# A hybrid decoder step: every second piece of pages multiplied in plain float32, and another opening of the input projection

## The chip, the cores and the metric

The kernel runs on one core of a Trainium2 chip. The metric is device time of one execution in microseconds (us); lower is better. The core has a matrix engine (TensorE, PE in the profile; its weight loads are listed as PEld), VectorE (DVE), ScalarE (ACT), GpSimd (POOL) and SyncE (SP), which here only issues transfers. Each engine works through its own list of instructions in order and waits on semaphores that others raise.

## What is computed

One layer of a decoder with two parallel groups of heads, for 512 prompt positions and 8 x 8 sampled positions (T = 576 columns), model width 2048:

```python
x -> rms_norm -> one input projection, split by columns into
     u, o, z, i/f gates          (mLSTM group: 4 heads x 256)
     q, kv (6 x 4 x 64), gates, az   (sparse attention group: 16 heads x 64, 4 KV heads)
# sparse attention of a sampled position over 4096 past positions in pages of 128:
seg = past rows in segments of 16
per = einsum(seg, w1)                 # "compress", first layer: what the pieces below multiply
hid = per[:-1, 0] + per[1:, 1] + bias
out = einsum(silu(hid), w2)           # compressed keys and values
# outputs of both groups, each with its SiLU gate -> one output projection -> residual -> gated embedding
```

All inputs are float32. Products that are to keep float32 accuracy are made in one of two ways. **Split**: an operand x is held as high part (x rounded to the reduced format `fp32r`, by ScalarE) and low part (x minus the high part, by VectorE), and TensorE makes three products, high x high, low x high and high x low. **Plain**: one float32 matmul, with no work on the other engines.

## The kernel before

Four phases follow each other: `project_in` (0 to about 670 us), the mLSTM heads (to 890), `attend_prompt` (to 1187), then `attend_samples` and `project_out`.

**project_in** computes the input projection column block by column block. A block of 128 columns is an *item* (`ITEMS`, line 102): a kind (`u`, `o`, `z`, `az`, `q`, ...) and a number. The first four items (`N0 = 4`, "plain" items, eight units of 8 x 6 matmuls) are made while the rest is still being prepared; then 20 pairs of items follow, each by seven products instead of eight (units `("pair", p, i)`, sums and differences of weight blocks and of x blocks, the latter called t1 to t4 and "mixed"); nine items close. For each unit ScalarE rounds the weights (`high(q)`, line 478) and VectorE subtracts (`low(q)`, line 653). What an item needs after its product is listed in `first` and `second`: `o`, `z` and `az` items pass through a sigmoid (three ScalarE steps, lines 487 to 489, and for `z` and `az` a VectorE product, line 798); a `u` item is only stored.

In the opening ScalarE rounds x, then for each of the 16 tiles of x takes squares (line 582) and scales the tile in place (line 566). POOL adds up the squares (line 933), TensorE sums them over the partitions (`token_squares`, line 378, called inside the third plain item), and ScalarE makes the factor `rstd` of it, without which no item can be evacuated. POOL also makes the difference t4 (line 935). The order of each engine's work is written out by hand.

**attend_prompt** has 64 steps d (`duos`: a pair of heads, one of two key sets, one of four blocks of queries). The main work of a step on TensorE: scores of step d+2 (line 1888), two *pieces* of pages (line 1788), the transposes of step d (line 1905; 2, 4, 6 or 8 by block of queries), and after each fourth step the products with the values (line 1921). On ScalarE, step d is: exponential (line 2019), every second step `hidden_split` (lines 1800 and 1801, which empties the accumulator of a finished half unit), the copy of the transposes of step d-1 (line 1980), and `pages_high` for the two pieces of step d+1 (line 1767). VectorE follows with `pages_low` (line 1773).

A *unit* is eight pages, multiplied in eight pieces; four steps use up a unit, and two units fit into the buffer `comp`. SyncE loads unit u when unit u-2 is used up:

```python
def load_unit(sp, B, a, u, numbers=None):
    if u >= 2:
        sp.wait_ge(B.h_done, 2 * (u - 1))
    if numbers is None:
        numbers = page_numbers(sp, B, a, u)
    for i, page in enumerate(numbers):
        sp.dma_start(B.comp[:, (u % 2) * UP + i, :], a["pages"][bass.ds(page, 1), :, 0:CH].rearrange("x p c -> p (x c)")).then_inc(
            B.comp_in[u % 2], 16)
```

(`page_numbers` reads the eight page numbers into registers.) The first `pages_high` of a unit waits until the unit's eight transfers have landed. There is one accumulator `pH`, so the first piece of a half unit waits for `hidden_split` of the half unit before. Sixteen pieces are multiplied ahead of the steps; `attend_prompt` multiplies units 0 to 17, the others are multiplied in `attend_samples` by plain matmuls (line 1742).

Of the kernel before, what the change touches and what calls it, by code (L numbers as in the profile page):

```python
# [96 lines left out]
class Buffers:  # L97
# [59 lines left out]
def project_in(nc, B, a, o):  # L157
# [7 lines left out]
    with Semaphores(nc) as sem, ExitStack() as ctx:  # L165
# [38 lines left out]
        prescaled, t_made, t4_made, t_high, t_low = (sem(n) for n in ("prescaled", "t_made", "t4_made", "t_high", "t_low"))  # L204
# [16 lines left out]
        def _(sp):  # L221
            def load(loads, i):
                if i >= len(loads):
                    return
                m, slot, free = loads[i]
                if free > 0:
                    sp.wait_ge(wlo_done, free)
                elif slot == 4:
                    sp.wait_ge(t_low, 2)
                    sp.wait_ge(t4_made, 1)  # L230
                sp.dma_start(raw[slot], a["w_in"][m]).then_inc(w_in[slot], 16)
# [111 lines left out]
        def _(pe):  # L343
# [37 lines left out]
            def plain(q, j, h):  # L381
# [65 lines left out]
        def _(act):  # L447
# [131 lines left out]
            for k in range(KD):  # L579
# [10 lines left out]
            s_.activation(rstd[:], rstd[:], ACT.Exp, scale=-0.5).then_inc(rs_ready, 1)  # L590
            high(7)
            first(0)
# [5 lines left out]
            for p in range(NPAIR):  # L598
                q, ja = PLAIN + 7 * p, first_of(p)
                high(q + 2)  # L600
                first(ja - 2 if p >= 1 else 1)
                keep(p, 0, kept1, ja - 1)
                high(q + 3)
                keep(p, 1, kept5, ja)
                if p == 0:
                    act.wait_ge(t4_made, 1)
                    s_.activation(mixed_hi[:, 2], t4, ACT.Copy).then_inc(t_high, 1)
                high(q + 4)
                first(ja - 1 if p >= 1 else 2)
                high(q + 5)  # L610
                if p == 0:
                    first(3)
# [24 lines left out]
        def _(dve):  # L637
# [196 lines left out]
            low(3)  # L834
            dve.wait_ge(small_in, 16 * SMALL)
            step(v.tensor_scalar(B.qnw[:], B.qnw[:], SCALE, None, ALU.mult))
            low(4)
            dve.wait_ge(prescaled, HK)
# [4 lines left out]
            low(6)  # L843
            dve.wait_ge(rs_ready, 1)
            evacuate(0)
            low(7)
            dve.wait_ge(t_made, 1)
            v.tensor_tensor(t2, t2, t1, ALU.subtract).then_inc(t_made, 1)
            mix_low(mixed_lo[:, 0], t1, mixed_hi[:, 0], 1)
            first(0)  # L850
# [7 lines left out]
            for p in range(NPAIR):  # L858
# [8 lines left out]
                first(ja - 2 if p >= 1 else 1)  # L867
                if p == 0:
                    mix_low(mixed_lo[:, 1], t3, mixed_hi[:, 1], 2)
                low(q + 4)  # L870
                if p == 0:
                    mix_low(mixed_lo[:, 2], t4, mixed_hi[:, 2], 4)
                low(q + 5)
                inner(p)
                if p == 0:
                    first(2)
                first(ja - 1)
                if p >= 1:
                    second(ja - 2)
# [34 lines left out]
        def _(pool):  # L914
# [841 lines left out]
def pages_high(nc, act, B, piece):  # L1756

    half_unit, y = divmod(piece, 4)
    u, x = divmod(half_unit, 2)
    if x + y == 0:  # L1760
        act.wait_ge(B.comp_in[u % 2], 16 * UP * (u // 2 + 1))
    if half_unit >= 1:
        if y == 3:
            act.wait_ge(B.h_done, half_unit)
        else:
            act.wait_ge(B.piece_done, 3 * (half_unit - 1) + y + 1)
    nc.scalar.activation(B.page_hi[y].rearrange("p k n c -> p n k c"), part_of(B.comp, piece), ACT.Copy).then_inc(B.page_high, 1)  # L1767


def pages_low(nc, dve, B, piece):  # L1770

    dve.wait_ge(B.page_high, piece + 1)
    nc.vector.tensor_tensor(part_of(B.comp_lo, piece), part_of(B.comp, piece), B.page_hi[piece % 4].bitcast(F32).rearrange("p k n c -> p n k c"),  # L1773
# [3 lines left out]
def hidden_pieces(nc, pe, B, pH, piece):  # L1777
# [5 lines left out]
    pe.wait_ge(B.page_low, piece + 1)  # L1783
    low = part_of(B.comp_lo, piece)
    for k in range(2):
        high = B.page_hi[y][:, k]
        for i, (w, f) in enumerate(((B.cw1_hi, high), (B.cw1_hi, low[:, :, k]), (B.cw1_lo, high))):
            last = nc.tensor.matmul(pH[half_unit % len(pH)][:], w[x][:, 2 * y + k, :], f, start=y + k + i == 0, stop=y == 3 and k == 1 and i == 2)
    last.then_inc(B.h_done if y == 3 else B.piece_done, 1)
# [23 lines left out]
def attend_prompt(nc, B, a, o):  # L1813
# [8 lines left out]
    with Semaphores(nc) as sem, ExitStack() as ctx:  # L1822
# [148 lines left out]
        def _(act):  # L1971
# [24 lines left out]
            high(0, 4)  # L1996
            s_.activation(B.cw1_hi[1], B.cw1[:, 1], ACT.Copy).then_inc(cw_high, 1)
            high(4, 6)
            compressed_exp(0)
            high(6, 7)  # L2000
            hidden_split(nc, act, B, pH, 0)
            high(7, 8)
            compressed_exp(1)
            high(8, 11)
            hidden_split(nc, act, B, pH, 1)
            high(11, 12)
            compressed_copied(0)
            high(12, 15)
            hidden_split(nc, act, B, pH, 2)
            high(15, 16)  # L2010
            hidden_split(nc, act, B, pH, 3)
            compressed_copied(1)
            for d in range(ND):
# [7 lines left out]
                if d == 0:  # L2021
                    high(16, 16 + PIECES)
# [4 lines left out]
                if d + 1 < ND:  # L2027
                    high(16 + PIECES * (d + 1), 16 + PIECES * (d + 2))
# [12 lines left out]
        def _(dve):  # L2041
# [63 lines left out]
            low(0, 4)  # L2105
            weights_low(1)
            compressed(0)
            low(4, 6)
            compressed(1)
            low(6, 8)  # L2110
            compressed_prob(0)
            low(8, 9)
            compressed_prob(1)
            low(9, 12)
            maximum(0)
            hidden_added(nc, dve, B, 0)
            low(12, 16)
            for d in range(ND):
# [993 lines left out]
```

## Time and profile before

| | |
|---|---|
| median of the runs | 1993.93 us (1989.13 to 1996.72) |
| the profiled execution | 2001.33 us, span 1999.7 us |
| mean granted TensorE clock | 0.975 |
| busy share of the span | PE 95%, DVE 58%, ACT 45%, POOL 9% |

The span is what the profiler sees of the execution; the durations below come from that one execution. "Granted clock" is the share of TensorE's full clock (2.4 GHz) that was given; half is the lower of its two levels. An entry `[5.96 <-POOL p_rk L933]` says that the engine stood idle for 5.96 us before this instruction, and that line 933 on POOL ended the wait.

### The profile page before, as it was taken

The numbers are of one execution on the slowest core, as the hardware profiler recorded it, in microseconds if no ns is written. First come the engines' busy times: TensorE is split into PE (matmuls) and PEld (weight loads), VectorE is DVE, ScalarE is ACT, GpSimd is POOL, SyncE is SP. The second block draws the span as 40 slices with busy tenths as digits, with TensorE's granted clock in tenths as the row PEclk, the third lists the DMA queues.
The fourth block names the chain that finished last, engine by engine and source line by source line (L and its number), as shares of the span: only waits on it lengthen the run. The fifth ranks groups of instructions, "written<-read, shape, count | busy, mean of one in ns | idle before, by whom it ended". The sixth has DMA issues, their size and how long they took to land. (4 is left out here: it accounts for less than half of the span.)

```text
span 1999.7 us, 38669 instructions
## 1 busy us (share of the span) xinstructions
PE 1894.4 (95%) x14703; PEld 1639.2 (82%) x14703; DVE 1156.0 (58%) x2075; ACT 898.4 (45%) x1740; POOL 174.8 (9%) x282
## 2 busy tenths in 40 slices
PE   7899999999999899997999988999998999999998
PEld 7799999999999656576767665666665999999998
DVE  4887877777765544447787764555555422253332
ACT  7555554544444233326777763434342411142322
POOL 4200000000000211100000001221111111000000
PEclk9899999999999999978999998999999999999999
DMA  5244544334375534334444449999958722313320
GB/s 195 92 131 154 162 159 140 108 116 127 118 209 159 187 110 176 122 118 146 155 134 149 162 137 327 330 325 335 333 213 301 233 85 85 95 51 117 119 72 24
DMA packets 179979, 325.63 MB, mean 163 GB/s; under 512 B 34894, under 2 KB 88783, under 8 KB 177235
## 3 DMA queue, kind: packets, MB, share of 16 engines
q1 hardware_dynamic: 166680, 284.88, 42.9%
q0 software_dynamic: 11520, 37.76, 5.1%
q8 instruction: 117, 1.92, 0.4%
q10 hardware_dynamic: 1594, 0.53, 0.1%
q14 instruction: 68, 0.55, 0.1%
HBM read 286.65 MB, written 44.72 MB: 166 GB/s over the span
## 5 line engine op out<-in xcount | busy, mean ns | idle before, releaser
L2724 PE MATMUL o_mm<-o_feat_hi,o_w_hi 128*128 128x288 f32 x1024 | 219.5, 296 | 0.3 <-DVE o_feat_lo L2881 0.3
L2724 PE MATMUL o_mm<-o_feat_hi,o_w_lo 128*128 128x288 f32 x1024 | 219.4, 296 | 0.0
L2724 PE MATMUL o_mm<-o_feat_lo,o_w_hi 128*128 128x288 f32 x1024 | 219.2, 296 | 0.0
L415 PE MATMUL mm<-x_hi,w_hi 128*128 128x288 f32 x640 | 193.4, 302 | 3.5 <-DVE w_lo L653 2.9
L415 PE MATMUL mm<-x_lo,w_hi 128*128 128x288 f32 x640 | 189.0, 295 | 0.0
L415 PE MATMUL mm<-x_hi,w_lo 128*128 128x288 f32 x640 | 189.0, 295 | 0.0
L653 DVE TENSOR_TENSOR w_lo<-region,w_hi 128x1024 fp32r<-128x1024 f32 x96 | 120.0, 1250 | 88.1 <-ACT w_hi L478 84.5
L478 ACT ACTIVATE w_hi<-region 128x1024 fp32r<-128x1024 f32 x96 | 101.4, 1057 | 147.9 <-PE mm L415 94.4
L2724 PEld LDWEIGHTS o_mm<-o_feat_hi,o_w_hi 128*128 128x128 f32 x1024 | 165.0, 189 | 0.8 <-issue 0.7
L2724 PEld LDWEIGHTS o_mm<-o_feat_hi,o_w_lo 128*128 128x128 f32 x1024 | 165.0, 189 | 0.0
L2724 PEld LDWEIGHTS o_mm<-o_feat_lo,o_w_hi 128*128 128x128 f32 x1024 | 165.0, 189 | 0.0
L415 PE MATMUL mm<-mixed_hi,w_hi 128*128 128x288 f32 x480 | 141.8, 295 | 1.2 <-ACT w_hi L478 1.2
L415 PE MATMUL mm<-mixed_lo,w_hi 128*128 128x288 f32 x480 | 141.6, 295 | 0.0
L415 PE MATMUL mm<-mixed_hi,w_lo 128*128 128x288 f32 x480 | 141.3, 294 | 0.0
L415 PEld LDWEIGHTS mm<-x_hi,w_hi 128*128 128x128 f32 x640 | 120.8, 189 | 4.5 <-ACT w_hi L478 3.1
L415 PEld LDWEIGHTS mm<-x_lo,w_hi 128*128 128x128 f32 x640 | 120.8, 189 | 0.6
L415 PEld LDWEIGHTS mm<-x_hi,w_lo 128*128 128x128 f32 x640 | 120.7, 189 | 0.0
L1773 DVE TENSOR_TENSOR a_comp_lo<-wide,a_page_hi 128x512 fp32r<-128x512 f32 x144 | 92.9, 688 | 47.8 <-ACT a_page_hi L1767 47.7
L1742 PE MATMUL s_pH<-wide,region 128*128 128x256 f32 x448 | 108.7, 393 | 1.6 <-PEq L93 1.4
L400 PE MATMUL mm<-x_hi,w_hi 128*128 128x288 f32 x416 | 91.3, 302 | 13.3 <-DVE w_lo L653 13.1
L653 DVE TENSOR_TENSOR w_lo<-fresh,w_hi 128x1024 fp32r<-128x1024 f32 x60 | 73.5, 1224 | 51.0 <-ACT w_hi L478 51.0
L1742 PEld LDWEIGHTS s_pH<-wide,region 128*128 128x128 f32 x448 | 84.0, 194 | 18.2 <-issue 6.5
(513 smaller groups left out, 4222.9 us busy)
## 6 DMA issues: line engine op xcount, KB each, us to landing
wide<-pages SPq DMA_DIRECT2D x256, 256.0 KB, 4.7
region<-w_in SPq DMA_DIRECT2D x76, 512.0 KB, 3.7
s_kv<-pages POOLq DMA_DIRECT2D x128, 256.0 KB, 7.5
s_kv<-pages SPq DMA_DIRECT2D x128, 256.0 KB, 6.9
fresh<-w_in SPq DMA_DIRECT2D x20, 512.0 KB, 4.1
m_state<-state SPq DMA_DIRECT2D x4, 2056.0 KB, 10.7
s_wnd<-win_pages SPq DMA_DIRECT2D x8, 1024.0 KB, 9.5
wide<-w_out SPq DMA_DIRECT2D x8, 1024.0 KB, 9.1
```

The lines of the kernel that those rows point to most:

```text
L400: last = nc.tensor.matmul(mm[:, slot_of(j), y, 0:HALF], w[:, q % RING, kk, :], f[:, k, y * HALF:(y + 1) * HALF], start=k == 0 and i == 0, ...
L415: last = nc.tensor.matmul(dst, w[:, q % RING, kk, :], f[:, kk, :], start=kk == 0 and i == 0, stop=kk == HK - 1 and i == 2)
L478: s_.activation(whi[:, q % RING], src, ACT.Copy).then_inc(whi_done, 1)
L653: v.tensor_tensor(wlo[:, q % RING], src, whi[:, q % RING].bitcast(F32), ALU.subtract).then_inc(wlo_done, 1)
L1742: last = nc.tensor.matmul(pH[half_unit % len(pH)][:], B.cw1[:, x, k, :], B.comp[:, slot:slot + UP, k * 64 + x * 32:k * 64 + x * 32 + 32], ...
L1773: nc.vector.tensor_tensor(part_of(B.comp_lo, piece), part_of(B.comp, piece), B.page_hi[piece % 4].bitcast(F32).rearrange("p k n c -> p n k ...
L2724: last = nc.tensor.matmul(mm[:, j % 2, x, 0:HALF], w[:, j % 2, k, :], f[:, k, cols], start=k == 0 and i == 0, stop=k == KD - 1 and i == 2)
```

## The change

The order of items changes: four `u` items open instead of four `az` items, and all eight `az` items stand among the pairs. In the opening the running sum of the squares and the difference t4 go from POOL to VectorE; ScalarE takes the last eight squares first and scales the tiles after that; the sum over the partitions is asked for four steps of k earlier. In `attend_prompt` only the even pieces are split; an odd piece is multiplied by plain float32 matmuls. A split is now numbered c = piece / 2, with four buffers; step d of ScalarE makes the one split c = 10 + d, that is piece 20 + 2d, of step d+2, and makes it directly after the exponentials. The load of units is untouched.

```diff
-ITEMS = ([("az", n) for n in range(4, 8)]
-         + [("o", n) for n in range(8)] + [("z", n) for n in range(8)] + [("az", n) for n in range(4)] + [("key", n) for n in range(4)]
-         + [("q", n) for n in range(8)] + [("u", n) for n in range(8)]
+ITEMS = ([("u", n) for n in range(4)]
+         + [("o", n) for n in range(8)] + [("z", n) for n in range(8)] + [("az", n) for n in range(8)] + [("key", n) for n in range(4)]
+         + [("q", n) for n in range(8)] + [("u", n) for n in range(4, 8)]
...
-                    if (j, h, kk) == (2, 1, 4):
+                    if (j, h, kk) == (2, 1, 0):
                         token_squares()
...
+            for k in range(HK):
+                square(k)
                 act.wait_ge(squared, k + 1)
                 prescale(k)
-                if k in (5, 8, 12, 15):
-                    high(3 + (5, 8, 12, 15).index(k))
-            mix_high(mixed_hi[:, 0], t1, 1)
+                if k == 5:
+                    high(3)
+            for k in range(HK, KD):
+                square(k)
+                if k == HK + 1:
+                    high(4)
+            act.wait_ge(squared, KD)
+            for k in range(HK, KD):
+                prescale(k)
+                if k == HK + 3:
+                    high(5)
...
+            def add(k):
+                dve.wait_ge(squared, k + 1)
+                if k >= 2:
+                    dve.wait_ge(added, k - 1)
+                v.tensor_tensor(rk[:], stg[:, 0, :] if k == 1 else rk[:], stg[:, k % 3, :], ALU.add).then_inc(added, 1)
...
+                    dve.wait_ge(t_made, 3)
+                    v.tensor_tensor(t4, t4, t2, ALU.subtract).then_inc(t_made, 1)
                     mix_low(mixed_lo[:, 1], t3, mixed_hi[:, 1], 2)
...
-            for k in range(1, KD):
-                pool.wait_ge(squared, k + 1)
-                if k >= 2:
-                    pool.wait_ge(added, k - 1)
-                g.tensor_tensor(rk[:], stg[:, 0, :] if k == 1 else rk[:], stg[:, k % 3, :], ALU.add).then_inc(added, 1)
-            pool.wait_ge(t_made, 3)
-            g.tensor_tensor(t4, t4, t2, ALU.subtract).then_inc(t4_made, 1)
...
+def pages_high(nc, act, B, c):
+
+    u = c // 4
+    if c % 4 == 0:
         act.wait_ge(B.comp_in[u % 2], 16 * UP * (u // 2 + 1))
...
+    if c >= 4:
+        act.wait_ge(B.piece_done, c - 3)
+    nc.scalar.activation(B.page_hi[c % 4].rearrange("p k n c -> p n k c"), part_of(B.comp, 2 * c), ACT.Copy).then_inc(B.page_high, 1)
...
+    if y % 2 == 0:
+        pe.wait_ge(B.page_low, piece // 2 + 1)
...
+    else:
+        for k in range(2):
+            last = nc.tensor.matmul(out, B.cw1[:, x, 2 * y + k, :], part_of(B.comp, piece)[:, :, k], start=False, stop=y == 3 and k == 1)
+        if y == 3:
+            last.then_inc(B.h_done, 1)
...
             hidden_split(nc, act, B, pH, 2)
-            high(15, 16)
+            high(7, 9)
             hidden_split(nc, act, B, pH, 3)
             compressed_copied(1)
+            high(9, 10)
             for d in range(ND):
...
-                if d == 0:
-                    high(16, 16 + PIECES)
+                if d + 2 < ND:
+                    high(10 + d, 11 + d)
                 if d >= 2 and d % 2 == 0:
                     hidden_split(nc, act, B, pH, 4 + d // 2 - 1)
                 if d >= 1:
                     copied(d - 1)
-                if d + 1 < ND:
-                    high(16 + PIECES * (d + 1), 16 + PIECES * (d + 2))
...
                 scale(d)
-                if d == 0:
-                    low(16, 16 + PIECES)
-                if d + 1 < ND:
-                    low(16 + PIECES * (d + 1), 16 + PIECES * (d + 2))
+                if d + 2 < ND:
+                    low(10 + d, 11 + d)
```

## Rows read from the trace of the kernel before

**Rows 1.** The page, busy time, share of the span and instructions of each engine.

```profile
PE 1894.4 (95%) x14703; PEld 1639.2 (82%) x14703; DVE 1156.0 (58%) x2075; ACT 898.4 (45%) x1740; POOL 174.8 (9%) x282
```

**Rows 2.** Busy time by stretch: length, PE, PEld, DVE, ACT, POOL, granted clock, DMA share, GB/s.

```profile
75.00:550.00 475.00, 470.12 (x3498) 466.74 (x3498) 370.73 (x437) 244.65 (x328) 0.97 (x6) 1.00 0.42 134
```

**Rows 3.** Timeline, TensorE in the opening: start, us, operation, [idle before <- releaser].

```profile
56.74 0.82 PE L378 MATMUL aux<-p_rk,ones 128*128 128x288 f32 x1 [5.96 <-POOL p_rk L933]
...
85.32 0.58 PE L415 MATMUL mm<-x_hi,w_hi 128*128 128x288 f32 x1 [2.92 <-DVE w_lo L653]
...
100.95 0.37 PE L415 MATMUL mm<-mixed_hi,w_hi 128*128 128x288 f32 x1 [1.21 <-ACT w_hi L478]
...
104.91 0.37 PE L415 MATMUL mm<-x_hi,w_hi 128*128 128x288 f32 x1 [0.54 <-issue]
```

**Rows 4.** Busy time by stretch, the two after long waits; columns as in rows 2.

```profile
56.70:61.20 4.50, 4.46 (x15) 3.92 (x16) 0.68 (x1) 2.13 (x3) 0.00 (x0) 0.50 0.26 105
...
85.30:88.40 3.10, 3.08 (x13) 3.10 (x14) 3.10 (x4) 3.10 (x4) 0.00 (x0) 0.50 0.03 5
```

**Rows 5.** Timeline, TensorE in the attention of the prompt: start, us, operation.

```profile
942.85 1.04 PE L1905 MATMUL a_pT<-ident,a_p 128*128 128x128 f32 x8
...
1058.18 1.04 PE L1905 MATMUL a_pT<-ident,a_p 128*128 128x128 f32 x8
...
1067.94 0.36 PE L1788 MATMUL a_pH<-a_page_hi,a_cw_hi 128*128 128x256 f32 x1
...
1073.16 1.03 PE L1905 MATMUL a_pT<-ident,a_p 128*128 128x128 f32 x8
...
1166.62 1.04 PE L1905 MATMUL a_pT<-ident,a_p 128*128 128x128 f32 x8
```

**Rows 6.** Timeline, SyncE's page transfers in the same round.

```profile
1063.27 3.95 SPq L1728 DMA_DIRECT2D wide<-pages  x8
```

**Rows 7.** Timeline, ScalarE in the same round: start, us, operation, [idle before <- releaser].

```profile
1063.97 0.60 ACT L2019 ACTIVATE a_p<-a_pS,region 128x384 f32<-128x384 f32 x1
...
1067.09 0.38 ACT L1800 ACTIVATE wide<-a_pH 64x256 f32<-64x256 f32 x1 [2.43 <-PE a_pH L1788]
...
1072.49 1.15 ACT L1767 ACTIVATE a_page_hi<-wide 128x512 fp32r<-128x512 f32 x2 [0.93 <-DMA wide<-pages]
```

**Rows 8.** Groups by line (busy, mean ns | idle), and ScalarE's timeline at 23 us.

```profile
L933 POOL TENSOR_TENSOR p_rk<-p_rk,p_stage 128x576 f32<-128x576 f32 x14 | 27.6, 1969 | 2.0
...
L753 DVE TENSOR_TENSOR p_stage<-p_stage,p_rstd 128x576 f32<-128x576 f32 x20 | 15.2, 760 | 0.7
...
62.62 2.55 DVE L848 TENSOR_TENSOR landing<-landing 128x2304 f32<-128x2304 f32 x1
...
23.45 0.67 ACT L582 ACTIVATE p_stage<-landing 128x576 f32<-128x576 f32 x1
...
24.15 0.78 ACT L566 ACTIVATE landing<-landing,normw 128x576 f32<-128x576 f32 x1
...
L478 ACT ACTIVATE w_hi<-region 128x1024 fp32r<-128x1024 f32 x96 | 101.4, 1057 | 147.9 <-PE mm L415 94.4 <-PE mm L400 48.1 <-DVE region L680 5.4
```

**Rows 9.** TensorE's piece matmuls, split and plain: timeline, and durations min/median/max.

```profile
1011.31 0.28 PE L1788 MATMUL a_pH<-a_page_hi,a_cw_hi 128*128 128x256 f32 x1
...
1012.02 0.28 PE L1788 MATMUL a_pH<-a_page_hi,a_cw_hi 128*128 128x256 f32 x1
...
1199.13 3.62 PE L1742 MATMUL s_pH<-wide,region 128*128 128x256 f32 x16
...
L1742 PE MATMUL s_pH<-wide,region x448: 377/379/794, 1190.1 to 1478.3; 128*128 128x256 f32 x150
```

**Rows 10.** Groups by line, ScalarE's share of a split.

```profile
L1767 ACT ACTIVATE a_page_hi<-wide 128x512 fp32r<-128x512 f32 x144 | 83.1, 628 | 19.5 <-DMA wide<-pages 15.6 <-PE a_pH L1788 3.8
```

**Rows 11.** Waits of 890 to 1190 us: us in total, times, longest.

```profile
PE a_pS L1888 <- ACT a_p L2019: 12.0, 19, 1.7
```

**Rows 12.** Timeline, ScalarE ahead of unit 2.

```profile
928.18 2.20 ACT L1767 ACTIVATE a_page_hi<-wide 128x512 fp32r<-128x512 f32 x4 [0.98 <-DMA wide<-pages]
```

More of the change, by code:

```diff
@@ L203, in project_in @@
             "xhi_done", "xlo_done", "squared", "added", "ssq_done", "rs_ready"))
[L204 removed]
+        prescaled, t_made, t_high, t_low = (sem(n) for n in ("prescaled", "t_made", "t_high", "t_low"))
         again_high, again_low = sem("again_high"), sem("again_low")
@@ L578, in _, with square @@
                     high(i)
-            for k in range(KD):
+            def square(k):
                 if k >= 3:
@@ L590, in _ @@
             s_.activation(rstd[:], rstd[:], ACT.Exp, scale=-0.5).then_inc(rs_ready, 1)
+            high(6)
+            mix_high(mixed_hi[:, 0], t1, 1)
             high(7)
-            first(0)
             high(8)
@@ L600, in _ @@
                 high(q + 2)
-                first(ja - 2 if p >= 1 else 1)
+                if p >= 1:
+                    first(ja - 2)
                 keep(p, 0, kept1, ja - 1)
@@ L604, in _ @@
                 keep(p, 1, kept5, ja)
+                high(q + 4)
                 if p == 0:
[L606 to L609, printed above, removed]
+                    mix_high(mixed_hi[:, 2], t4, 4)
+                else:
+                    first(ja - 1)
                 high(q + 5)
-                if p == 0:
-                    first(3)
                 if p >= 1:
@@ L833, in _ @@
                     low(i)
-            low(3)
+            def add(k):
[3 more added lines that the diff above has]
+                v.tensor_tensor(rk[:], stg[:, 0, :] if k == 1 else rk[:], stg[:, k % 3, :], ALU.add).then_inc(added, 1)
+            for k in range(1, 6):
+                add(k)
             dve.wait_ge(small_in, 16 * SMALL)
             step(v.tensor_scalar(B.qnw[:], B.qnw[:], SCALE, None, ALU.mult))
+            low(3)
+            for k in range(6, HK + 2):
+                add(k)
             low(4)
+            for k in range(HK + 2, KD):
+                add(k)
             dve.wait_ge(prescaled, HK)
@@ L842, in _ @@
             v.tensor_tensor(t3, t2, t3, ALU.subtract).then_inc(t_made, 1)
-            low(6)
             dve.wait_ge(rs_ready, 1)
             evacuate(0)
-            low(7)
+            low(6)
             dve.wait_ge(t_made, 1)
             v.tensor_tensor(t2, t2, t1, ALU.subtract).then_inc(t_made, 1)
+            low(7)
             mix_low(mixed_lo[:, 0], t1, mixed_hi[:, 0], 1)
-            first(0)
             low(8)
@@ L866, in _ @@
                 low(q + 3)
-                first(ja - 2 if p >= 1 else 1)
-                if p == 0:
+                if p >= 1:
+                    first(ja - 2)
+                else:
+                    dve.wait_ge(t_made, 3)
+                    v.tensor_tensor(t4, t4, t2, ALU.subtract).then_inc(t_made, 1)
                     mix_low(mixed_lo[:, 1], t3, mixed_hi[:, 1], 2)
                 low(q + 4)
-                if p == 0:
-                    mix_low(mixed_lo[:, 2], t4, mixed_hi[:, 2], 4)
                 low(q + 5)
@@ L875, in _ @@
                 if p == 0:
-                    first(2)
-                first(ja - 1)
-                if p >= 1:
+                    mix_low(mixed_lo[:, 2], t4, mixed_hi[:, 2], 4)
+                else:
+                    first(ja - 1)
                     second(ja - 2)
@@ L1753, in part_of, with pages_low @@
     return comp[:, slot:slot + UP, :].rearrange("p n (k x c) -> p n k x c", k=8, x=2)[:, :, 2 * y:2 * y + 2, x, :]
[L1756 to L1760, printed above, removed]
+def pages_high(nc, act, B, c):
+    u = c // 4
+    if c % 4 == 0:
         act.wait_ge(B.comp_in[u % 2], 16 * UP * (u // 2 + 1))
[L1762 to L1773, printed above, removed]
+    if c >= 4:
+        act.wait_ge(B.piece_done, c - 3)
+    nc.scalar.activation(B.page_hi[c % 4].rearrange("p k n c -> p n k c"), part_of(B.comp, 2 * c), ACT.Copy).then_inc(B.page_high, 1)
+def pages_low(nc, dve, B, c):
+    dve.wait_ge(B.page_high, c + 1)
+    nc.vector.tensor_tensor(part_of(B.comp_lo, 2 * c), part_of(B.comp, 2 * c), B.page_hi[c % 4].bitcast(F32).rearrange("p k n c -> p n k c"),
                             ALU.subtract).then_inc(B.page_low, 1)
@@ L1782, in hidden_pieces @@
         pe.wait_ge(B.h_split, half_unit + 1 - len(pH))
[L1783 to L1789, printed above, removed]
+    out = pH[half_unit % len(pH)][:]
+    if y % 2 == 0:
+        pe.wait_ge(B.page_low, piece // 2 + 1)
+        low = part_of(B.comp_lo, piece)
+        for k in range(2):
+            high = B.page_hi[(piece // 2) % 4][:, k]
+            for i, (w, f) in enumerate(((B.cw1_hi, high), (B.cw1_hi, low[:, :, k]), (B.cw1_lo, high))):
+                last = nc.tensor.matmul(out, w[x][:, 2 * y + k, :], f, start=y + k + i == 0, stop=False)
+        last.then_inc(B.piece_done, 1)
+    else:
+        for k in range(2):
+            last = nc.tensor.matmul(out, B.cw1[:, x, 2 * y + k, :], part_of(B.comp, piece)[:, :, k], start=False, stop=y == 3 and k == 1)
+        if y == 3:
+            last.then_inc(B.h_done, 1)
 def hidden_split(nc, act, B, pH, half_unit):
```

31 lines of the change are left out of this document (15 added, 16 removed).

## The prediction

> **What bounds the kernel now.** I read the page's busy shares first, then busy time by stage, then the two stretches that the change touches. TensorE is busy 95% of the span [rows 1], so a change pays only where TensorE waits, or where its own work changes. From 75 to 550 us (the pairs of weight columns) it works 470.1 of 475 us [rows 2]. The two stretches are the opening ahead of that and the attention of the prompt, 890 to 1190 us.
>
> In the opening the reader is to see four starts after a wait: 5.96 us for the running sum of squares that POOL makes, then 2.92, 1.21 and 0.54 us for weight splits that come late behind it [rows 3]. Each of the two long waits is followed by a stretch at the lower clock level: granted share 0.50 (1.2 of 2.4 GHz) for 4.5 us after the first and for 3.1 us after the second [rows 4].
>
> The attention stage goes in rounds. Its 64 steps d take two pieces of pages each, so four steps use up one unit of eight pages, and the eight transposes of every fourth step follow directly on the unit's last piece. From 942.85 to 1166.62 there are 14 such rounds, 15.98 us each [rows 5]. The units have two buffers: SyncE may load unit u when unit u-2 is used up. Unit u-2 ended at 1058.18; the eight page transfers were issued from 1063.27 on [rows 6]; ScalarE's first split of the new unit could start at 1072.49 after waiting 0.93 us for the DMA [rows 7]. So **a unit lands 14.3 us after the end of the unit before last**, and a round is 16 us: the load is almost as long as the round. Today this costs little because ScalarE asks for the new unit in the last step of a round, after everything else of that step.
>
> **The change, part by part.**
>
> *Opening.* The adds of squares go from POOL (1.97 us each, 15 of them in a chain) to VectorE, where an operation of that shape is 0.76 us [rows 8]. ScalarE squares the last eight tiles without the scaling between them: from 23.45 us eight squares with scaling (0.67 + 0.78), two weight splits (1.06) and eight squares alone end near 42.5 us [rows 8], and the last add follows within 1.5 us. TensorE asks for the sum at about 47.5 us (its wait began at 56.74 - 5.96 = 50.8; the request is 24 matmuls of 0.13 us earlier than before). The 5.96 us go, and with them the 2.25 us that half a clock costs in 4.5 us. Four `az` items with three ScalarE steps and a VectorE product each leave the opening for `u` items with none. That frees VectorE early enough for the 2.92, 1.21 and 0.54 us, and the 1.55 us of clock behind the 2.92, to go too: 10.6 + 3.8 = 14.4 us. What is late next: VectorE now carries 15 adds (12 us) and the t4 difference (2.55 us by the row of the same size [rows 8]) in front of weight splits; walking its order with these durations leaves waits of about 0.6 us before the sixth unit and 0.3 us or so in the first pair, 1 us together. **-13.5 us**; bounds -8 (the waits behind the first one stay) and -15. The `az` items meet the pairs instead, where TensorE is the bound and has the cover; nothing there. On SyncE the four opening stores wait only for the evacuation instead of the gate, so its queue is not held longer. The column order of the weights follows the items; same DMAs.
>
> *Plain pieces.* A split piece is six matmuls of 256 columns at 118 ns (six from 1011.31 to 1012.02): 0.71 us. A plain matmul shows as two records; sixteen records take 3.62 us, the last 0.38, so 0.216 us per record and 0.432 per matmul [rows 9]. One for three: +77 ns, and 72 pieces of two make **+11.1 us of TensorE work**. A rule would make it more: the Trainium skill (FP8 and Floating Point Precision, on how FP32 is computed) says that true FP32 takes four passes through the array, which against three passes is one third more, 4 x 118 = 474 ns per matmul and +17 us; the rows show 432 ns for the same 256 columns, so the rows decide. In exchange ScalarE loses 72 splits of 0.63 us [rows 10] and VectorE the subtractions that go with them. TensorE waits 12.0 us in this stage for ScalarE's exponentials [rows 11], which these splits delay; most of that could go. By these two terms alone the stage would come out about even.
>
> *The place of the remaining splits.* This decides. Step d of ScalarE now does: exponential of d, then the split of piece 20+2d, **then** the eviction of the finished half unit and the copy of step d-1. A split now serves two steps ahead instead of one, and stands in front instead of at the end. So the first split of a new unit stands right behind the exponential of the third step of a round, where before it stood at the end of the fourth. That exponential ended at 1064.57, and the unit landed at 1072.49 [rows 7]: **ScalarE will stand at this wait for some 8 us in every round.** Behind it are queued: the eviction of the half unit, for which the next half unit's first piece waits (there is a single accumulator), the copy of step d-1, for which the transposes of d wait, and the next exponential. TensorE reaches that piece at 1067.94, that is 9.76 us after the round began [rows 5] (10.1 with two more plain pieces), and stops. VectorE stands too, since its own half of the split waits for ScalarE's.
>
> So a round becomes serial. From the end of one unit: 14.3 us to the landing; 0.55 us split (two took 1.15 [rows 7]), 0.8 us eviction (two halves of 0.38 us [rows 7]) and some 0.15 us of handing over; then what TensorE still has to do in the round, 1067.94 to 1073.16 less the 0.63 us wait in it, and 0.31 for two plain pieces: 4.9 us. Together **20.7 us instead of 16.0**. No operation between them can be overlapped: the next load starts only when this unit's last piece is done. And TensorE has by then idled about 5 us, between the two waits of the opening, 5.96 us with 4.5 us at half clock and 2.92 us with 3.1 [rows 3, 4]; I take 4 us at half clock, 2 us lost: **22.7 us**. The plain matmuls of the round's first half lie inside the wait and cost nothing; so do the compressed scores of step 16. The waiting splits are those of units 3 to 17. The first falls on a round that starts late anyway, so 14 rounds are stretched: 14 x (22.7 - 16.0) = **+94 us**; without the loss of clock 14 x 4.7 = +66.
>
> *Before and after those rounds.* The wait of 0.98 us for unit 2 at 928.18 [rows 12] now stands before the first exponential instead of behind it: about +2 us, bounds 0 and +5. After the last waiting round one unit is left: +0.5.
>
> *Sum.* -13.5 + 94 + 2 + 0.5 = +83 us on the profiled 2001.3 us, 2084. That execution is 0.4% above the median of the runs, 1993.9; on that scale the forecast is **2077 us**.
>
> **Rivals.** (A, forecast) The wait holds every round and the clock falls in each: 2077.
>
> (B) The wait holds, but TensorE's clock stays up or recovers at once, since the idle time is shorter than I count or broken up: -13.5 + 66 + 2.5 = +55, 2049. For it: waits of 0.5 to 1.2 us in the opening left no stretch of half clock as the two long ones did. Against: the 2.92 us wait did [rows 3, 4].
>
> (C) Faster: pages land before ScalarE asks. Then the stage is TensorE's own work: +11.1 us, less some 9 of the 12.0 us of waits [rows 11], with the opening: -13.5 + 2 = about -11.5, 1982. It decides if a unit lands within about 8.6 us of the end of the unit before last, so that split and eviction fit into TensorE's 10.1 us. The transfers alone, from the first issue to the first split, took 9.2 us and the issue came 5.1 us after the unit's end [rows 5 to 7]; the change touches neither. The Trainium skill (Trainium Kernel Development and Optimization, Best Practices) would have double buffering overlap the loads with compute; by that rule alone this rival would hold.
>
> (D) As A, but VectorE's new adds come late and the opening gives nothing: 2090. For it: behind the 5.96 us it was VectorE's splits that came late [rows 3]. Against it is the walk above.
>
> **Chances.** A 0.62, B 0.20, C 0.10, D 0.08. The range reaches from B with the opening's best, a little below 2049, to D with half a microsecond more per round, 2098: 2038 to 2098; C lies outside it. Half a per cent, some 10 us, is about what a measurement of this kernel can tell from no change. C is faster (0.10); a mixture in which only part of the rounds wait would end near no change (0.04); the rest is slower (0.86).
>
> **What would show it.** Right: in the waits, ScalarE's page split waits for the DMA some 8 us about 14 times, over 100 us where it was 15.6; the rounds of eight transposes stand about 22 us apart; the TensorE clock in 945 to 1260 us is well under 1; the opening has no wait for POOL, and the first pair's matmuls start some 8 us earlier. Wrong: rounds of 15 to 16 us (C), or of 20 to 21 at full clock (B); landings much sooner than 14 us after a unit's end; or a new long wait of TensorE for VectorE's weight splits before 100 us (D).

## The result, and the profile after

| | median, us | lowest to highest | profiled execution | span | clock |
|---|---|---|---|---|---|
| before | 1995.33 (4 runs) | 1989.13 to 1999.40 | 2001.33 | 1999.7 | 0.975 |
| after | 2073.42 (4 runs) | 2070.64 to 2084.43 | 2084.43 | 2082.8 | 0.959 |

The changed kernel is slower: the ratio of the times is 1.0411 with a 95% interval of 1.0373 to 1.0450. Both profiled executions took longer than the median of their kernel, and in both TensorE ran the mLSTM heads at a granted clock of 0.89 (670.0 to 902.3 us before, 655.7 to 888.4 after, 232 and 233 us), where the traces of the experiments have 0.93 to 0.95 and 223 to 227 us for that stage; so traces are compared below by stretches and not by their spans. The first view of the page of after shows the work of each engine: VectorE, ScalarE and POOL each lost some 37 to 40 us of it against [rows 1]. TensorE gained 35 us of busy time, a part of it at half clock, and yet its share of the span fell from 95% to 93%.

```profile
PE 1929.5 (93%) x14559; PEld 1656.4 (80%) x14559; DVE 1116.3 (54%) x2019; ACT 861.8 (41%) x1668; POOL 137.5 (7%) x266
```

The second view, the 40 slices of the span, says where to look. Up to slice 16 and from slice 26 on the granted clock is 0.9 or more; in eight of the nine between them (833 to 1302 us), which hold the attention of the prompt, it is lower.

```profile
PEclk9999999999999999788988888999999999999999
```

The view by stretch, of after, then puts numbers on it (length; busy time of PE, PEld, DVE, ACT, POOL; granted clock; DMA share; GB/s). The pairs of weight columns are full, 480.9 of 481 us (470.1 of 475 in [rows 2], which still hold some of the opening's waits). In the attention of the prompt TensorE works 304.6 of 390 us, at a mean clock of 0.87. The two stretches behind it meet at the end of one wait: 21.9 us up to it, in which TensorE is idle for 5.45, then 4.3 us at half clock.

```profile
69.00:550.00 481.00, 480.87 (x3595) 478.13 (x3595) 379.49 (x461) 247.97 (x332) 0.97 (x6) 1.00 0.44 139
880.00:1270.00 390.00, 304.63 (x1774) 216.84 (x1774) 175.76 (x391) 180.76 (x473) 6.59 (x12) 0.87 0.34 112
1084.20:1106.10 21.90, 16.45 (x100) 11.54 (x99) 9.11 (x21) 10.13 (x28) 0.00 (x0) 0.90 0.28 97
1106.20:1110.50 4.30, 4.30 (x16) 3.77 (x16) 2.61 (x7) 2.42 (x6) 1.07 (x2) 0.50 0.36 122
```

Who waits for whom is in the waits of 890 to 1290 us of after (us in total, times, longest). ScalarE's page split stood 128.4 us for the DMA, 17 times. TensorE stood 66.1 us for the eviction of the accumulator, which is queued behind that split. The waits for exponentials [rows 11] are down to a single one.

```profile
ACT a_page_hi L1779 <- DMA wide<-pages: 128.4, 17, 10.2
...
PE a_pH L1802 <- ACT region L1820: 66.1, 17, 5.9
...
PE a_pS L1907 <- ACT a_p L2037: 7.9, 1, 7.9
```

The timeline of TensorE in after shows the rounds. The eight transposes that close a unit stand at 933.41 first and at 1250.03 fourteen rounds later: 316.62 / 14 = 22.62 us a round, where [rows 5] give 15.98.

```profile
933.41 1.04 PE L1924 MATMUL a_pT<-ident,a_p 128*128 128x128 f32 x8
...
1090.41 1.04 PE L1924 MATMUL a_pT<-ident,a_p 128*128 128x128 f32 x8
...
1106.20 0.58 PE L1802 MATMUL a_pH<-a_page_hi,a_cw_hi 128*128 128x256 f32 x1 [5.55 <-ACT region L1820]
...
1109.35 1.49 PE L1924 MATMUL a_pT<-ident,a_p 128*128 128x128 f32 x6
...
1113.66 1.04 PE L1924 MATMUL a_pT<-ident,a_p 128*128 128x128 f32 x8
...
1250.03 1.04 PE L1924 MATMUL a_pT<-ident,a_p 128*128 128x128 f32 x8
```

The timeline of SyncE in the same round of after, the issue of the next unit's eight transfers:

```profile
1095.51 3.95 SPq L1744 DMA_DIRECT2D wide<-pages  x8
```

And the timeline of ScalarE there, in after: the last exponential before the split, the split, and the two halves of the eviction.

```profile
1095.23 0.58 ACT L2037 ACTIVATE a_p<-a_pS,region 128x384 f32<-128x384 f32 x1
...
1104.86 0.63 ACT L1779 ACTIVATE a_page_hi<-wide 128x512 fp32r<-128x512 f32 x1 [8.95 <-DMA wide<-pages]
1105.39 0.36 ACT L1819 ACTIVATE wide<-a_pH 64x256 f32<-64x256 f32 x1
1105.77 0.38 ACT L1820 ACTIVATE region<-a_pH 64x256 f32<-64x256 f32 x1
```

Read from the unit's end at 1090.41: its buffer is free, 5.1 us later SyncE issues the transfers (1095.51), 9.35 us later they have landed and the split begins (1104.86). ScalarE was ready for it from 1095.9 on and stood 8.95 us. The eviction follows at once, and TensorE, which had come to the next half unit's first piece at 1100.65 (1106.20 - 5.55), goes on at 1106.20, at half clock: six transposes take 1.49 us, eight at full clock 1.04.

The 83.1 us between the two spans add up from the rows. At the first page split the stage begins 13.9 us earlier than before; this is the opening. ScalarE's timeline of before, then of after:

```profile
902.29 2.19 ACT L1767 ACTIVATE a_page_hi<-wide 128x512 fp32r<-128x512 f32 x4 [9.58 <-DMA wide<-pages]
```

```profile
888.38 1.15 ACT L1779 ACTIVATE a_page_hi<-wide 128x512 fp32r<-128x512 f32 x2 [10.03 <-DMA wide<-pages]
```

From there to the first closed unit of the row of rounds it takes 45.03 us where it took 40.56: +4.5. The fourteen rounds are 316.62 - 223.77 = +92.85 us, and the last unit is 0.3 us shorter. -13.9 + 4.5 + 92.85 - 0.3 = +83.1.

### The profile page after: what moved, and what is told of

Read it like the earlier page. It is cut to its first block and busy times, and to the rows that moved or that the text cites. A ratio compares the mean times of both kernels' runs of the same rounds, so it can differ in the third digit from the quotient of the medians.

```text
span 2082.8 us, 38230 instructions
## 1 busy us (share of the span) xinstructions
PE 1929.5 (93%) x14559; PEld 1656.4 (80%) x14559; DVE 1116.3 (54%) x2019; ACT 861.8 (41%) x1668; POOL 137.5 (7%) x266
## 5 line engine op out<-in xcount | busy, mean ns | idle before, releaser
L1802 PE MATMUL a_pH<-a_page_hi,a_cw_hi 128*128 128x256 f32 x144 | 52.1, 362 | 75.2 <-ACT region L1820 66.1
L400 PE MATMUL mm<-x_hi,w_hi 128*128 128x288 f32 x416 | 90.6, 300 | 13.5 <-DVE w_lo L664 13.3
L1779 ACT ACTIVATE a_page_hi<-wide 128x512 fp32r<-128x512 f32 x72 | 45.3, 632 | 138.5 <-DMA wide<-pages 138.5
```

Of the source, the lines that this page charges most:

```text
L1779: nc.scalar.activation(B.page_hi[c % 4].rearrange("p k n c -> p n k c"), part_of(B.comp, 2 * c), ACT.Copy).then_inc(B.page_high, 1)
L1802: last = nc.tensor.matmul(out, w[x][:, 2 * y + k, :], f, start=y + k + i == 0, stop=False)
```

## The experiments

Theory: the round is serial because the first split of a unit is asked for too early in ScalarE's list, ahead of the eviction; some 2 us a round are lost to the clock besides. Rivals: the plain matmuls themselves cost the time; or it is the length of a load that decides, wherever the split stands. All runs but one start from the changed kernel; the times of before beside them were 1994.14 us (first four runs below) and 1995.25 (last four).

| run | median, us | ratio to before | 95% interval |
|---|---|---|---|
| late_split | 1978.28 | 0.9923 | 0.9906 to 0.9939 |
| open_only | 1978.53 | 0.9924 | 0.9907 to 0.9940 |
| early_numbers | 1985.00 | 0.9958 | 0.9941 to 0.9975 |
| keep_warm | 2051.37 | 1.0288 | 1.0271 to 1.0305 |
| end_two_ahead | 2036.69 | 1.0198 | 1.0163 to 1.0233 |
| items_only | 1988.81 | 0.9976 | 0.9957 to 0.9995 |
| late_early | 1974.56 | 0.9888 | 0.9862 to 0.9913 |
| open_early | 1976.47 | 0.9893 | 0.9867 to 0.9920 |

**late_split: the split at the end of the step, one step ahead.** Everything else of the change stays, the plain pieces included.

```diff
...
 # ScalarE, step d
-                if d + 2 < ND:
-                    high(10 + d, 11 + d)
+                if d == 0:
+                    high(8, 9)
                 if d >= 2 and d % 2 == 0:
                     hidden_split(nc, act, B, pH, 4 + d // 2 - 1)
                 if d >= 1:
                     copied(d - 1)
+                if d + 1 < ND:
+                    high(9 + d, 10 + d)
...
```

(What is left out are the splits ahead of the steps, one of which now comes in step 0, and the same move in VectorE's list.)

> The changed kernel with one thing put back: the split of a step stands at the end of ScalarE's step again, after the copy, and serves the next step (piece 18+2d instead of 20+2d). Every second piece stays plain. Theory 1 (the round is serial because ScalarE waits for the new unit in front of the eviction, the copy and the next exponential): ScalarE's waits for the pages fall from 128 us to under 25 us in the stage, rounds fall from 22.6 us to between 15.3 and 16.3 us, the whole to 1978 to 1990 us. Theory 2 (the plain float32 pieces, or the new balance of the engines, lengthen the rounds, and the wait for the pages only takes up the slack): rounds stay above 20 us, the whole above 2040 us.

Measured: 1978.28 us, 95 us less than the changed kernel, for moving one instruction behind two others and one step nearer to its use. Its rounds go from 925.34 to 1145.61, 14 of 15.73 us. The loads are as long as they were (the unit that ended at 1069.47 is followed by a split at 1083.64, 14.17 us later); ScalarE now waits for them 21.6 us in all, 16.9 of it ahead of the rounds (waits of 870 to 1290 us of late_split):

```profile
ACT a_page_hi L1779 <- DMA wide<-pages: 21.6, 10, 10.3
```

So neither the plain matmuls nor the length of a load makes the kernel slow by itself; the place of the split does.

**open_only: the new opening with the old attention, all pieces split.**

```diff
...
-                if d + 2 < ND:
-                    high(10 + d, 11 + d)
...
+                if d + 1 < ND:
+                    high(16 + PIECES * (d + 1), 16 + PIECES * (d + 2))
...
```

> The changed opening of the input projection with the attention of the kernel before (all pieces split, splits at the end of a step). Both theories: the opening is worth -13.5 us whatever the attention does, so 1978 to 1984 us; the first wait of TensorE of over 1 us after the first matmul comes only behind the projection. If the gain of the opening were lost again in the pairs (more az items there), 1990 us or more. Against late_split it also gives what the plain pieces are worth by themselves: theory 1 says within 6 us of each other.

Measured: 1978.53 us; 15.6 us under before, so the opening gains that much. Against late_split, which has the plain pieces, there is no difference that can be told (0.25 us). The views by stretch and of waits show why. Of late_split, 870 to 1180 us:

```profile
870.00:1180.00 310.00, 286.31 (x1851) 205.22 (x1850) 188.81 (x424) 187.89 (x486) 12.71 (x26) 0.96 0.46 151
```

Of open_only, the same stretch:

```profile
870.00:1180.00 310.00, 276.44 (x1999) 206.85 (x1999) 230.14 (x497) 223.16 (x559) 14.10 (x26) 0.97 0.46 153
```

Of open_only, waits of 870 to 1290 us:

```profile
PE a_pS L1904 <- ACT a_p L2035: 11.9, 17, 1.7
```

Of late_split, the same waits:

```profile
PE a_pS L1907 <- ACT a_p L2036: 2.1, 2, 1.7
```

The plain pieces take 35 us of work off ScalarE and 41 off VectorE and put 9.9 us on TensorE (286.31 - 276.44); in exchange TensorE's waits for exponentials go from 11.9 us to 2.1. TensorE is the bound, and for it the two terms cancel.

**early_numbers: the page numbers are read before the wait for the buffer.** The split keeps its place ahead of the eviction; only the load gets shorter.

```diff
-                load_unit(sp, B, a, u)
+                load_unit(sp, B, a, u, page_numbers(sp, B, a, u))
```

> The changed kernel, but SyncE reads a unit's eight page numbers into registers before it waits for the buffer instead of after. Same transfers, same order on every other engine. The load starts some 4.7 us sooner after a unit's end. Theory 1: each of the 14 rounds gets shorter by that, from 22.6 to 17 to 18 us (a little more than 4.7 us, since TensorE idles less and keeps its clock longer), the whole falls by 60 to 80 us to 1993 to 2013 us. Theory 2: rounds do not hang on the landing, the whole stays above 2055 us.

Measured: 1985.00 us, better than the 1993 to 2013 of that text, and rounds of (1147.65 - 919.54) / 14 = 16.29 us where it had 17 to 18. The timeline of SyncE of early_numbers has the issue 0.34 us after the unit's end (1066.84) instead of 5.1:

```profile
1067.18 4.31 SPq L1744 DMA_DIRECT2D wide<-pages  x8
```

ScalarE's first split of that unit comes 9.66 us after the end instead of 14.45 (timeline of ScalarE, early_numbers):

```profile
1076.50 0.63 ACT L1779 ACTIVATE a_page_hi<-wide 128x512 fp32r<-128x512 f32 x1 [4.17 <-DMA wide<-pages]
```

And the waits of early_numbers, 870 to 1290 us:

```profile
ACT a_page_hi L1779 <- DMA wide<-pages: 68.8, 16, 10.3
...
PE a_pH L1802 <- ACT region L1820: 8.0, 10, 1.5
```

ScalarE still waits in 13 of the 14 rounds, 3.3 to 5 us in all but one of them, but it has that much to spare: TensorE waits for the eviction at most 1.5 us at a time, and the clock stays up (0.99 in 890 to 1130 us). 4.8 us less of load gave back 6.3 us a round, since the loss of clock went with the long wait. The rival on the length of a load holds as far as this: with the split in front, a landing 9.7 us after the unit's end costs little (16.29 us a round against 15.73) and one at 14.5 costs 22.62.

**keep_warm: ten matmuls whose result is overwritten, ahead of the scores of every fourth step.** TensorE meets them in the stretch in which it would stand idle.

```diff
+                if d % 4 == 0 and d >= 4:
+                    keep_running(nc, B, pS[:, 0, 0, UC:CH], 10)
                 for g2 in range(2):
```

> The changed kernel with ten float32 matmuls of 256 columns added on TensorE in each round, into a part of a score bank that nobody reads, right before the scores of the first step of the next round, that is where TensorE is about to stand still for some 5 us. They add 4.3 us of work per round. If the lower clock after the wait is a term of the round of about 2 us (forecast A): rounds fall from 22.6 to 20.6 to 21.2 us, the whole by 18 to 28 us, to 2045 to 2056 us, and no stretch at half clock follows the wait. If the clock costs nothing there (rival B's arithmetic with other terms making up the rest): unchanged within 4 us. If the added work does not fit into the wait: slower, up to 2085 us.

Measured: 2051.37 us, 22 us less than the changed kernel with more work for TensorE. Its rounds go from 931.16 to 1218.10, 20.50 us each, 2.1 less than after, and they run at full clock. Views by stretch of the fourteen rounds, of after, keep_warm and late_split:

```profile
933.41:1250.03 316.62, 251.00 (x1470) 176.89 (x1469) 141.34 (x323) 148.82 (x396) 6.59 (x12) 0.88 0.32 104
```

```profile
931.16:1218.10 286.94, 280.76 (x1749) 206.16 (x1748) 140.80 (x321) 149.01 (x396) 6.60 (x12) 1.00 0.35 114
```

```profile
925.34:1145.61 220.27, 219.20 (x1469) 154.02 (x1468) 143.00 (x317) 148.93 (x391) 6.59 (x12) 1.00 0.45 149
```

The waits of keep_warm, 870 to 1290 us, say that the cause is untouched:

```profile
ACT a_page_hi L1779 <- DMA wide<-pages: 133.6, 17, 9.8
...
PE a_pH L1802 <- ACT region L1820: 6.0, 9, 0.9
```

So of the 6.6 us that a round grew, at most 4.5 (20.50 - 15.98) are the serial chain and at least 2.1 the clock; in seven of the fourteen rounds the added matmuls fill the whole wait, and a little of them may stand over. The busy time gives 2.3: TensorE needs 251.0 us in the rounds of after for the work that takes 219.2 in late_split. The medians differ by 22 us and not by 14 x 2.1, since keep_warm adds its matmuls once before the rounds too: from the first page split to the first closed unit it takes 50.83 us where after takes 45.03, 5.8 less.

**end_two_ahead: the split still two steps ahead, but behind the eviction and the copy.** This tells the order within a step from the number of steps ahead.

```diff
-                if d + 2 < ND:
-                    high(10 + d, 11 + d)
                 if d >= 2 and d % 2 == 0:
                     hidden_split(nc, act, B, pH, 4 + d // 2 - 1)
                 if d >= 1:
                     copied(d - 1)
+                if d + 2 < ND:
+                    high(10 + d, 11 + d)
```

> The changed kernel, still splitting for two steps ahead, but at the end of ScalarE's step, behind the eviction and the copy. ScalarE waits for the landing as long as before; only the next exponential is queued behind it now. Theory 1, by what stands in the queue: from the landing 0.55 us split, 1.5 us exponential, 0.9 us scores and 1.6 us pieces, a round of 19 us at full clock, up to 21 us if the clock falls after the wait: 2023 to 2050 us, so part of the loss stays. If the place in the step were all that matters, and not how far ahead the split is: below 1990 us. If the place does not matter: 2070 us or more.

Measured: 2036.69 us over 2 runs; rounds of (1201.39 - 925.23) / 14 = 19.73 us. The wait only changed its victim. Waits of end_two_ahead, 870 to 1240 us:

```profile
ACT a_page_hi L1779 <- DMA wide<-pages: 54.1, 16, 9.9
PE a_pS L1907 <- ACT a_p L2037: 43.7, 14, 8.4
```

The accumulator is emptied in time now, but the next exponential stands behind the split, and TensorE waits for it 14 times. Against after, the order within the step is worth 2.9 us a round (22.62 - 19.73), one step less ahead a further 4.0 (19.73 - 15.73): undone in this order, the larger part of the harm is that the split is asked for a step earlier than the unit can have landed. A split in front of the eviction but for the next step alone was not run.

**items_only: the kernel before with the new order of items and nothing else.**

```diff
-ITEMS = ([("az", n) for n in range(4, 8)]
+ITEMS = ([("u", n) for n in range(4)]
...
-         + [("q", n) for n in range(8)] + [("u", n) for n in range(8)]
+         + [("q", n) for n in range(8)] + [("u", n) for n in range(4, 8)]
```

> The kernel before with the new order of items alone (four u items open; POOL still adds the squares). If the opening's gain comes mostly from the squares: the wait of 6 us for POOL stays and only the later waits (2.9, 1.2, 0.5 us and the clock behind the first) go: 1988 to 1991 us. If the items alone free the opening: 1982 us or less. If they give nothing without the earlier sum: 1994 us.

Measured: 1988.81 us over 10 runs, a quarter of a per cent under before, with an interval (0.05 to 0.43%) that nearly reaches none. That text expected the second long wait to go too; it did not. TensorE in items_only, timeline of the opening:

```profile
57.56 2.26 PE L378 MATMUL aux<-p_rk,ones 128*128 128x288 f32 x4 [5.97 <-POOL p_rk L933]
...
85.49 0.58 PE L415 MATMUL mm<-x_hi,w_hi 128*128 128x288 f32 x1 [2.86 <-DVE w_lo L653]
```

Both long waits of [rows 3] are there still; only the 1.21 and 0.54 us are gone. The last matmul of the pairs starts at 549.18 us before, at 548.31 in items_only and at 534.95 after. This trace of items_only was 0.82 us late already at its first long wait (57.56 against 56.74), up to which the engines do the same work in both. Counted from there, and with POOL still at its two jobs, the order of items gives 1.7 of the opening's 14.2 us, and the other edits (the squares and t4 on VectorE, the new order on ScalarE, the earlier request) give the rest, with them the 2.9 us that I had put down to the `az` items. The ratio says -4.8 us, with bounds of -1 and -8.6 from its interval; 1.7 lies inside.

Why the second wait stayed is in VectorE's list, which shows no gap from the split at 61.47 (62.30 in items_only) to the one that ends the wait. VectorE's timeline of before has the `az` product beside POOL's difference t4, and the next product after it:

```profile
67.55 5.72 DVE L798 TENSOR_TENSOR p_stage<-p_stage,p_square 128x576 f32<-128x576 f32 x1
...
86.93 0.76 DVE L798 TENSOR_TENSOR p_stage<-p_stage,p_square 128x576 f32<-128x576 f32 x1
```

POOL's timeline of before:

```profile
65.25 7.41 POOL L935 TENSOR_TENSOR landing<-landing 128x2304 f32<-128x2304 f32 x1 [8.65 <-DVE landing L848]
```

In items_only the `az` product is gone, and the weight split that takes its place is held instead. VectorE's timeline, then POOL's:

```profile
68.38 6.21 DVE L653 TENSOR_TENSOR w_lo<-region,w_hi 128x1024 fp32r<-128x1024 f32 x1
...
77.63 1.22 DVE L653 TENSOR_TENSOR w_lo<-fresh,w_hi 128x1024 fp32r<-128x1024 f32 x1
```

```profile
66.07 7.42 POOL L935 TENSOR_TENSOR landing<-landing 128x2304 f32<-128x2304 f32 x1 [8.66 <-DVE landing L848]
```

Both times VectorE's operation takes 5.0 us longer than its like and ends within 1.2 us after POOL's. Those 5.0 us are more than the 2.9 that TensorE waits. So the rows put the second wait on t4 being made by POOL, and the change takes t4 to VectorE; that this alone would have ended the wait is argued, since no run moved t4 by itself.

**late_early and open_early: late_split and open_only, each with the page numbers read early** (the diff of early_numbers on top).

> late_split with the page numbers read ahead of the wait as well. Theory 1: what is left of waits for pages in late_split (21.6 us of ScalarE, 4.0 us of it in front of unit 2 and the others below 1.6 us each) is hidden now; the start of the stage gains 2 to 5 us, the rounds next to nothing, since TensorE is the bound in them: 1972 to 1977 us. If the late landings still cost TensorE in the rounds of late_split, more: below 1970 us. If the waits cost nothing there: the same as late_split, 1978 us.

> open_only (all pieces split) with the page numbers read ahead of the wait. The exponentials are late there because of ScalarE's own work (two splits a step), not because of pages, so 1975 to 1979 us, at most 4 us less than open_only. If the page waits of 0.4 to 1.5 us were what holds TensorE there, 8 us less or more.

Measured: 1974.56 and 1976.47 us, 3.7 and 2.1 us under the medians of the same kernels without it, which were timed in another set of runs. The ranges of the first pair just miss each other (1974.10 to 1974.94, 1974.99 to 1978.90); those of the second overlap, so 2.1 us can't be told from none. late_early has the lowest median of this study, 1.1% under before and 4.8% under the changed kernel. What it wins over late_split is mainly one wait at the start of the stage, where late_split stood 4.33 us for the third unit's split (TensorE's timeline of late_split):

```profile
911.84 0.55 PE L1802 MATMUL a_pH<-a_page_hi,a_cw_hi 128*128 128x256 f32 x1 [4.33 <-DVE a_comp_lo L1785]
```

and late_early stands 0.85:

```profile
906.00 0.43 PE L1802 MATMUL a_pH<-a_page_hi,a_cw_hi 128*128 128x256 f32 x1 [0.85 <-DVE a_comp_lo L1785]
```

Its rounds are 15.74 us, those of late_split 15.73: with the split at the end of the step the loads are hidden either way.

## Why the prediction was right

**The rounds.** The mechanism and its price held: 22.62 us against 22.7, and without the loss of clock 20.50 (keep_warm) against 20.7. Term by term, in the round shown above, which took 23.25 us: the landing 14.45 us after the unit's end (14.3 was taken); split, eviction and handing over 1.34 (1.5); what TensorE then does to the next end 7.46 (4.9 and 2 for the clock). TensorE's idle time I put at about 5 us; in the fourteen rounds it was 64.8 / 14 = 4.6 in the mean (three of the 17 waits above, of under 0.5 us each, lie outside them). In 13 of the 14 the wait was 3.6 to 5.9 us and the 4.3 us behind it ran at a granted clock of 0.50 to 0.60; behind the one wait of 1.53 us it was 1.00. A section of the Trainium skill (TensorE: Matmul & The Clock Gate, HAM oscillation — how this bites in real kernels) tells of a matmul kernel in which each tile's work ends in a wait for a DMA, so that each tile starts again at the low clock and the loss is paid per tile. The trace agrees, in those 13 rounds.

**The opening.** -13.9 us against -13.5. The waits that were to come next (1 us) came about in their sum, not in their place: 0.76 us ahead of `token_squares`, and 0.93 us at 34.44 where before had 0.83 already; none over half a microsecond in the first pair. This is TensorE's timeline of after in the opening; nothing else of that length stands in 30 to 110 us.

```profile
34.44 0.50 PE L400 MATMUL mm<-x_hi,w_hi 128*128 128x288 f32 x2 [0.93 <-DVE w_lo L664]
...
48.21 1.21 PE L378 MATMUL aux<-p_rk,ones 128*128 128x288 f32 x4 [0.76 <-issue]
```

The step that failed is the cause given for the second part. "That frees VectorE early enough for the 2.92, 1.21 and 0.54 us" was said of the `az` items; items_only shows that it is true of the 1.21 and 0.54 alone. The 2.92 us and the 1.55 of clock behind them, 4.5 of the 14.4 us, stood in the sum for a wrong reason: by the rows of items_only they lie with POOL's t4, beside which VectorE lost 5.0 us with the `az` items and without them. That the total came out is luck in this part, since the change moved t4 as well.

**Before the rounds.** +4.5 us against +2, at the edge of the bound of +5. The mis-sized term is the wait for unit 2. I added what the row showed, 0.98 us [rows 12], and a little; but that row stands at the end of a step. Counted from the stage's first split the unit lands 1.0 us later than before (26.9 us, before 25.9), and it is asked for 6 us earlier (19.0, before 24.9). ScalarE's timeline of after:

```profile
915.32 0.63 ACT L1779 ACTIVATE a_page_hi<-wide 128x512 fp32r<-128x512 f32 x1 [7.98 <-DMA wide<-pages]
```

The first exponential is behind it, and TensorE waits for that (its timeline of after):

```profile
918.63 1.65 PE L1907 MATMUL a_pS<-ksel,landing 64*128 64x384 f32 x4 [7.88 <-ACT a_p L2037]
```

The same working that gave the wait of the rounds would have given this one: landing time less the time of asking.

**The plain pieces.** +9.9 us of TensorE's work against +11.1, and the waits for exponentials gone, 9.8 of 11.9 us: "about even", as forecast. The price of one is the same as in [rows 9]: 0.86 us for two in the timeline of TensorE of after (the next instruction starts at 1093.98).

```profile
1093.12 1.02 PE L1806 MATMUL a_pH<-wide,region 128*128 128x256 f32 x4
1093.98 0.38 PE L1924 MATMUL a_pT<-ident,a_p 128*128 128x128 f32 x2
```

**The rivals.** B, the wait without the loss of clock, was 2049; keep_warm built that case with matmuls added for it and measured 2051.37. C, pages in time, was 1982; late_split made it true by other means and measured 1978.28. C's condition, a landing within 8.6 us of the unit's end, agrees with early_numbers: the split came 9.66 us after it, and TensorE waited 0.8 us. D fell with the opening. Two buffers are there in every one of these kernels, and the runs show that they overlap the load with the work or not (15.73 or 22.62 us a round) by where in an engine's list the first use of the new buffer stands. The Trainium skill (Trainium Kernel Development and Optimization, Best Practices) advises to double-buffer so that DMA overlaps with compute; by that alone C would have held from the start, and late_split agrees with it while the changed kernel does not.

## What to carry to other kernels

A wait belongs as late in an in-order engine's list as its result allows, behind all that others wait for: one split moved past an eviction and a copy, and one step nearer to its use, was worth 95 us. Before work is made a step "more ahead", compare the time at which it will be asked for with the time at which its input can have landed, both counted from the event that frees the buffer. And look into a load for what needn't wait for the buffer: eight page numbers read 4.8 us earlier took 88 us off the changed kernel.

## What the runs showed of the hardware

A wait that TensorE spends on matmuls whose result is thrown away is cheaper than the same wait spent idle: keep_warm does more work and is 22 us faster, with a granted clock of 1.00 in the rounds instead of 0.88.

VectorE was slower while POOL worked on operations of the same kind. Beside POOL's difference t4 a product took 5.72 us instead of 0.76 and a split 6.21 instead of 1.22 (items_only, above), and each ended only after POOL's operation. Beside POOL's adds, from 27 to 57 us, VectorE's weight split of 128x1024 took 1.59 to 2.42 us before, and the same in items_only; ahead of the adds and behind t4 it took 1.21 to 1.23 in the same traces, and in the changed kernel, with POOL idle there, each takes 1.22 or 1.23. VectorE's timeline of before:

```profile
52.92 2.42 DVE L653 TENSOR_TENSOR w_lo<-region,w_hi 128x1024 fp32r<-128x1024 f32 x1
```

VectorE's timeline of after, the split that answers to it:

```profile
51.90 1.23 DVE L664 TENSOR_TENSOR w_lo<-region,w_hi 128x1024 fp32r<-128x1024 f32 x1
```

So the sum of squares cost less on VectorE than its 15 adds of 0.76 us: part of that came back in the splits beside it. That the two engines get in each other's way is what these comparisons show for these operations; no run moved POOL's work alone.
